# Expert weight loads without a surplus pass, router products first, turned attention weights copied first

### What is the reference?

```python
def moe(h, lp):
    t = h.reshape(-1, shp[-1])                     # 384 tokens
    s = jax.nn.sigmoid((t @ lp['w_router']).astype(F32))
    _, idx = lax.top_k(s + lp['b_router'].astype(F32), TOP_K)      # 4 of 32 experts
    ...
    hid = jax.nn.silu(jnp.einsum('td,edf->tef', t, lp['w_exp1'])) * jnp.einsum('td,edf->tef', t, lp['w_exp3'])
    routed = jnp.einsum('tef,efd->td', hid * gates[:, :, None], lp['w_exp2'])
    shared = (jax.nn.silu(t @ lp['w_sh1']) * (t @ lp['w_sh3'])) @ lp['w_sh2']
    return (routed + shared).reshape(shp)

def block_attn(q, k, v):          # one of the attention forms
    ...
    s = jnp.einsum('bhqd,bhkd->bhqk', qi, k).astype(F32) * scale
    p = jax.nn.softmax(s, axis=-1).astype(v.dtype)
    return jnp.einsum('bhqk,bhkd->bhqd', p, v)
```

### What was edited?

Three parts. The loop of further pairs loads the weights of its own pass at the head of the pass, in place of the next pass's weights; the loads ahead of the loop are dropped, and so are those that the last pass made for a pass that never comes. The counts waited for are lowered by one pass. In TensorE's program the shared expert's first step stands behind the router's second product, so two steps instead of three stand ahead of the third router product, and six instead of five behind it. On ScalarE, the copy of turned attention weights comes ahead of the projection's copy.

```diff
                         for i, (g, t) in enumerate(UNITS):
+                            b = i - LATE
+                            if 0 <= b < len(BATCHES):
+                                pt_evac(b)
                             proj_evac(u, g, t)
                             u += 1
-                            b = i - LATE
                             if b == -1:
...
-                            if 0 <= b < len(BATCHES):
-                                pt_evac(b)
                             if 0 <= b + 1 < len(BATCHES):
                                 exps(b + 1)
...
                         pairs = pairs_of(sp)
-                        es = [sp.value_load(unit_e[0:1, NE + i:NE + i + 1], min_val=0, max_val=NE - 1) for i in range(2)]
                         sp.wait_ge(S["up_mm"], FIRST - 1)
-                        for j in range(4):
-                            for i in range(2):
-                                more_up(sp, es[i], i, j).then_inc(S[f"more_up{j}"], 16)
                         sp.wait_ge(S["dn_mm"], FIRST - 1)
-                        for f in range(2):
-                            for i in range(2):
-                                more_down(sp, es[i], i, f).then_inc(S[f"more_down{f}"], 16)
+                        sp.sem_inc(S["more_used"], 4)
                         with sp.Fori(FIRST, pairs) as p:
-                            es = [sp.value_load(unit_e[0:1, bass.ds(2 * p + 2 + i, 1)], min_val=0, max_val=NE - 1) for i in range(2)]
+                            es = [sp.value_load(unit_e[0:1, bass.ds(2 * p + i, 1)], min_val=0, max_val=NE - 1) for i in range(2)]
                             for j in range(4):
                                 if j < 3:
                                     sp.wait_ge(S["more_used"], 4 * p - 4 * FIRST + j + 1)
                                 else:
-                                    sp.wait_ge(S["up_mm"], p + 1)
+                                    sp.wait_ge(S["up_mm"], p)
                                 for i in range(2):
                                     more_up(sp, es[i], i, j).then_inc(S[f"more_up{j}"], 16)
                             for f in range(2):
                                 if f == 0:
                                     sp.wait_ge(S["more_used"], 4 * p - 4 * FIRST + 4)
                                 else:
-                                    sp.wait_ge(S["dn_mm"], p + 1)
+                                    sp.wait_ge(S["dn_mm"], p)
                                 for i in range(2):
                                     more_down(sp, es[i], i, f).then_inc(S[f"more_down{f}"], 16)
 
-                        parts = sp.value_load(npairs[0:1, 1:2], min_val=64, max_val=16 * NMORE)
+                        parts = sp.value_load(npairs[0:1, 1:2], min_val=32, max_val=16 * NMORE)
...
                         back(0)
                         back(1)
-                        up(0, 0, 1)
                         pe.wait_ge(S["hT_v"], KC)
                         narrow(pe, 0, wn, hB_of(2), 2)
                         norm_turn(pe, xnB, 1, 1, LAST_NORM)
-                        up(0, 1, 3)
+                        up(0, 0, 2)
...
                         back(5)
-                        up(0, 3, 8)
+                        up(0, 2, 8)
...
-                        v(dve.tensor_scalar(npairs[:, 1:2], over[:, 5, 0:1], 32.0, 32.0, ALU.mult, ALU.add))
+                        v(dve.tensor_scalar(npairs[:, 1:2], over[:, 5, 0:1], 32.0, None, ALU.mult))
```

### What did one profiled run look like?

The page is one execution under the profiler, slowest core; times in us unless marked ns, Lnnn a source line. Parts: engine busy times, 40 slices in busy tenths (PEclk is TensorE's granted clock), DMA queues, the critical chain, the costliest instruction groups (busy, mean ns, idle before and its releaser), DMA issues. The chain is left out here.

```text
span 1313.3 us, 16356 instructions
## 1 busy us (share of the span) xinstructions
PE 1229.5 (94%) x6112; PEld 593.2 (45%) x6112; DVE 567.3 (43%) x1269; ACT 299.1 (23%) x665; POOL 128.8 (10%) x127
## 2 busy tenths in 40 slices
PE   4999999989999999999988998998989999999997
PEld 1443344456454444444444444556645444444443
DVE  0242323246655444444452442344765544444435
ACT  1301213342321111211113113335222111211111
POOL 0003100022101000000001130002210100000000
PEclk9999999999989999999998998998999999999999
DMA  9886664630149999999975321111015999999997
GB/s 385 330 327 267 261 240 168 245 103 17 65 171 419 422 421 423 422 422 422 407 289 210 118 85 60 65 64 69 17 64 200 421 422 424 422 423 422 422 397 262
DMA packets 50545, 354.27 MB, mean 270 GB/s; under 512 B 7950, under 2 KB 8846, under 8 KB 22302
## 3 DMA queue, kind: packets, MB, share of 16 engines
q1 hardware_dynamic: 42466, 332.85, 63.0%
q0 software_dynamic: 7712, 19.94, 4.2%
q10 hardware_dynamic: 290, 0.44, 0.1%
HBM read 353.69 MB, written 6.86 MB: 275 GB/s over the span
## 5 line engine op out<-in xcount | busy, mean ns | idle before, releaser
L863 PE MATMUL PS<-ring,hTa 128*128 128x512 f32 x672 | 304.0, 607 | 7.0 <-ACT hTa L327 6.4
L1776 PE MATMUL PS<-raw,hTa 128*32 128x512 f32 (+1 forms) x1472 | 240.8, 594 | 8.0 <-DMA raw<-in_w_up 7.9
L863 PEld LDWEIGHTS PS<-ring,hTa 128*128 128x128 f32 x672 | 126.6, 193 | 173.3 <-issue 166.0
L2076 DVE TENSOR_TENSOR big<-big,PS 128x512 f32<-128x512 f32 x192 | 123.3, 683 | 127.4 <-PE PS L1743 122.9
L1776 PEld LDWEIGHTS PS<-raw,hTa 128*32 128x32 f32 (+1 forms) x1472 | 72.5, 123 | 160.9 <-issue 146.8
L1782 PE MATMUL PS<-rawd,ring 128*32 128x512 f32 (+1 forms) x608 | 124.0, 597 | 0.5 <-ACT ring L1660 0.5
L1601 POOL DMA_INDIRECT hTa<-h_rows,idxi x38 | 38.0, 999 | 552.4 <-DVEq L1997 481.1
L1743 PE MATMUL PS<-yh,PTb 128*128 128x512 f32 x192 | 88.7, 462 | 0.2
L2086 DVE SCALAR_TENSOR_TENSOR ring<-PS,gs,ring 128x256 f32<-128x256 f32 x34 | 16.4, 484 | 155.1 <-ACT ring L1657 155.1
L1665 ACT ACTIVATE yh<-PS 128x1024 fp32r<-128x1024 f32 x34 | 34.8, 1024 | 193.3 <-PE PS L1743 185.8
L1743 PE MATMUL PS<-yl,PTb 128*128 128x512 f32 x192 | 75.8, 395 | 0.0
(11 more groups left out here) (332 smaller groups left out, 1447.4 us busy)
## 6 DMA issues: line engine op xcount, KB each, us to landing
raw<-in_w_up SPq DMA_DIRECT2D x64, 2048.0 KB, 18.0
rawd<-in_w_down SPq DMA_DIRECT2D x48, 1024.0 KB, 16.7
late<-in_w_ada SPq DMA_DIRECT2D x30, 1024.0 KB, 6.6
ring<-in_w_in SPq DMA_DIRECT2D x28, 1024.0 KB, 7.0
ring<-in_w_down SPq DMA_DIRECT2D x16, 1024.0 KB, 21.8
raw<-in_w_up SPq DMA_DIRECT2D x32, 512.0 KB, 9.3
gate<-in_w_ada SPq DMA_DIRECT2D x10, 1024.0 KB
ring<-in_w_out SPq DMA_DIRECT2D x8, 1024.0 KB, 4.9
```

The lines of the kernel that those rows point to most:

```text
L863: mm = pe.matmul(PS[:, proj_bank(u), :], hT[:, k, t * P:(t + 1) * P], ring[:, s, c * 512:(c + 1) * 512], start=(k == 0), stop=(k == 7))
L1776: mm = pe.matmul(PS[rows, 0, :], hTe[:, k, rows], raw[:, b, i, k, :], start=(k == 0), stop=(k == KC - 1))
L2076: return dve.tensor_tensor(at, at, PS[:, 6 + half, :], ALU.add)
```

### What were the times without the change?

| what | value |
|---|---|
| time, median of 3 runs | 1314.65 us (1313.45 to 1316.03) |
| the profiled execution | 1315.25 us, span 1313.3 us |
| TensorE busy (PE) | 1229.5 us, 94% of the span |
| VectorE, ScalarE, GpSimd busy | 567.3, 299.1, 128.8 us |
| HBM read | 353.69 MB |
| DMA while the expert pairs run | 422 GB/s, from the row of GB/s |
| issues of whole expert weights | 64 of 2048 KB (up), 64 of 1024 KB (down) |
| issues of pieces for further pairs | 32 of 512 KB (up), 16 of 512 KB (down) |
| ring<-in_w_in, median from issue to landing | 7.0 us |
| longest waits of TensorE | 11.4 us once at the start; 8.4 us in 18 waits for PT; 7.9 us in 12 waits for expert weights |

### Faster or slower?

Change in run time: -0.42%.

| | before | after |
|---|---|---|
| time, median of 20 runs each | 1315.04 us (1313.41 to 1320.02) | 1309.54 us (1305.62 to 1314.79) |
| profiled execution's span | 1313.3 us | 1309.3 us |
| HBM read | 353.69 MB | 341.11 MB |
| TensorE busy | 1229.5 us | 1231.7 us |

The ratio is 0.9958, with a 95% interval of 0.9947 to 0.9968: the kernel is 5.5 us faster (4.2 to 7.0 us), 0.42%.

The account below looks back on a forecast made before the run. TensorE was taken to bound the kernel, so only its idle time could be won: 4.5 + 2.5 = 7 us, less 0.5 us for batches the copy did not hinder, giving 1308.2 us, range 1304.0 to 1311.8.

Parts of the forecast that it names:

- the first term: Attention batches: turned tile copied first gives back 0.45 us in six 128-key and 0.2 us in twelve 384-key batches, about 4.5 us.
- term for the end of layer 0: End of layer 0: without surplus expert loads ahead, the next layer's weights land earlier and ScalarE restarts about 2.5 us earlier.
- The surplus of the last layer: Last layer: surplus loads are there too, but its stores wait for x, so nothing comes back.
- Loads of the further pair issued later: Further pair: loads wait for products ending at 1264.83 us, are needed from 1281.30 us, transfer takes 15 us and fits: 0 us.
- its strongest opposite case: Further pair's later loads leave TensorE waiting some 5 us in each of two layers, giving 1318 us; slower had 0.04.
- The router's products: Router: products come about one step earlier, but TensorE is busy until the next routing products, so 0 to 0.5 us.

### Why was the prediction right: the mechanisms held, the first term was too large and the second too small?

**The main cause.** The kernel became 5.5 us faster (ratio 0.9958, 0.9947 to 0.9968) because TensorE's idle time shrank at two places. At the start of layer 1 its wait fell from 6.4 us to 3.7 us, since the next layer's first weights no longer stood in the queue behind expert weights that nobody used. In the attention batches its waits for the first copied turned tile fell from 8.4 us to 6.2 us over 18 batches. Each alone, the first was measured at 3.3 us (ratio 0.9975, 0.9959 to 0.9992), the second at 2.5 us (0.9981, 0.9964 to 0.9997), the router's order at nothing (1.0002, 0.9985 to 1.0018). The three gains add up to 0.42%, which is the whole; with intervals of 0.16% on each side of every one, so close an agreement is chance.

**The sum: near, in part by luck.** The prediction was 1308.2 us, 6.5 us less than its 1314.65 us. Its term for the attention batches was 1.7 us too large and its term for the end of layer 0 some 1.2 to 1.8 us too small, and the two misses cancelled in the sum.

**Attention batches: right mechanism, term too large.** The prediction took 0.45 us for each of six batches with 128 keys and 0.2 us for each of twelve with 384 keys, which is 5.1 us, set down as about 4.5 us, and took off 0.5 us more for batches in which the copy was no hindrance: 4 us. The nine batches of layer 0 became 0.86 us shorter with this order alone and those of layer 1 1.41 us, 2.3 us in all. A single gain was nearly right, 0.38 us and 0.16 us. The count was wrong: only three batches of the first kind and seven of the second gain. In the other eight the transposes came later, in five because TensorE itself was 0.30 us late and in three because transposes for the modulation stood ahead of them, so that ScalarE had finished the projection's copy anyway. A row of a single batch was multiplied by the number of batches, although the total of 8.4 us over 18 waits already told that not all could be 0.73 us, and the rows of each batch, which would have told the two kinds apart, were not read. What the new order leaves is 0.33 to 0.35 us between the end of TensorE's transposes and its product, in all 18 batches, 6.2 us in sum.

**End of layer 0: right mechanism, term too small.** The prediction gave 2.5 us, from weights that land at 691.5 us while TensorE ends at 688.9 us, with the same pause between the last arrival and the restart. The wait fell by 2.7 us between the two profiles and by up to 3.5 us against other kernels with the old queue program, where it was 6.9 and 7.2 us. The prediction put nothing for what follows the wait: the first projection of layer 1 runs mostly at the lower granted clock and took 7.08 us before and 6.19 us after. From the layer's last work to the start of the second projection it is 14.61 to 14.99 us in the three kernels with the old queue program and 10.94 and 10.74 us in the two with the new one, so 3.7 to 4.3 us. The clock is part of that difference, and that it rises earlier because the wait is shorter is not shown. With all the surplus loads kept and only the next layer's weights issued ahead of the queue's wait for them, the wait was 4.5 us. So most of the shorter wait comes from the order of the queue, and the rest from surplus loads that no longer go ahead in it.

**The surplus of the last layer: right, no gain.** The change takes 12.6 MB from the traffic, half of it in the last layer. From layer 1's first expert pair to the first product of its last sums it is 265.89 us before and 266.09 us after: nothing.

**Loads of the further pair issued later: right, no cost.** The loads of the loop's pass now wait until the buffer is free. The prediction expected them to arrive in time, and its strongest opposite case was 5 us of waiting in each layer. The queue of the kernel after issues them so (timeline of the queue):

```profile
1262.55 7.43 SPq L1491 DMA_DIRECT2D raw<-in_w_up  x8
1270.29 6.89 SPq L1494 DMA_DIRECT2D rawd<-in_w_down  x4
```

and TensorE's chain in the same kernel shows the products that release them, the pair before, and the further pair:

```profile
1257.22 3.58 PE PS L1776 x16
1260.81 1.13 PE PS L1737 x4
1261.93 7.02 PE PS L1770 x32
...
1277.27 7.02 PE PS L1770 x32
...
1287.89 3.58 PE PS L1776 x16
```

The first release comes at 1260.80 us and the first load at 1262.55 us, 14.7 us ahead of the further pair. The prediction took this for the release of all pieces, and there it was too simple: the last pieces of the up weights also wait for the up products of the pair between, and those of the down weights for its down products, so the last of each were issued at 1269.6 and 1276.9 us. By the longest times to landing of these loads (9.8 and 9.1 us) they were there by 1279.4 and 1286.0 us, and the down products start at 1287.89 us, so the margin was about 2 us. The further pair's up products take 7.02 us and its down products 3.58 us, as long as those of the pairs before it, so no piece was late.

**The router's products: right, almost nothing.** The prediction gave 0 to 0.5 us, because TensorE is busy up to the next routing products whichever work comes first. With this order alone, the stretch from the section's start to the first expert pair is 0.30 us shorter in layer 1, and the time does not change. The 0.25 us in layer 0 are less than kernels with the old router order differ by there (47.06 to 48.36 us).

**What hid the sum.** The two profiled spans differ by 4.0 us, less than the medians do. The profile of before has a stretch of 9.9 us at a granted clock of 0.69 in layer 1, the profile of after one of 16 us at 0.68 in layer 0. The change did not bring them: the second begins before any changed instruction has run, and the kernel with the router's order alone has one like the first, 9.95 us at 0.70. The sum of the stage gains is 2.3 + 3.7 to 4.3 + 0.3 = 6.3 to 6.9 us, and the measured 5.5 us (4.2 to 7.0 us) agrees with it.

### What carries over to other kernels?

A wait that occurs many times must be read instance by instance before a gain is multiplied: the same line waited 0.73, 0.50 or some 0.34 us here, and only the first two kinds had something to give. A loop that loads ahead for its own next pass pays for its last loads in front of the next section's first loads; ask what stands behind them in the queue and who waits for that. Moving work among the steps of an engine that is busy all the while brought almost nothing here (0.3 us).

### What did the runs show of the hardware?

The profiles show two costs at a barrier of all engines. TensorE stands idle for 3.7 us or more at the start of layer 1, and it runs most of its first work there, and of the experts' section, at the lower of its two clocks, 1.2 GHz, before it goes to 2.4 GHz. In the stretches view of the kernel before, the first work of layer 1 and of layer 0's experts (the granted clock stands behind the busy times of the five engines, as a share of full speed, so that 0.50 is the lower clock all through):

```profile
695.30:701.50 6.20, 6.16 (x8) 2.59 (x9) 1.51 (x2) 2.06 (x4) 3.40 (x6) 0.56 0.96 347
363.50:369.60 6.10, 6.10 (x44) 3.80 (x45) 3.94 (x13) 2.33 (x4) 1.40 (x3) 0.50 0.74 250
```

and the same two places of the kernel after:

```profile
696.50:701.80 5.30, 5.28 (x8) 2.25 (x9) 1.51 (x2) 2.04 (x4) 3.39 (x6) 0.66 1.00 332
368.80:372.50 3.70, 3.67 (x40) 2.68 (x40) 3.60 (x10) 2.34 (x4) 0.74 (x2) 0.54 0.73 232
```

The slow stretch behind the barrier ahead of layer 0's experts lasted about 6.1 us in one profile and some 3.4 us in the other (0.54 over 3.70 us). That this has nothing to do with the router's order is shown by the kernel with the loads alone, whose stretch to the first expert pair is short as well (47.06 us). The Trainium skill, "TensorE: Matmul & The Clock Gate", Part 1, says that the point at which the clock goes up varies from run to run; these profiles agree, with 6.1 against some 3.4 us behind one barrier, and with 46.87 to 48.36 us for this stage in six kernels of nearly the same work.

This also sets how finely a time can be told here: the 20 runs of the kernel after lie between 1305.62 and 1314.79 us, 9.2 us apart, where the change is worth 5.5 us. A stage read from one instruction to another without a clock change inside it repeated within 0.02 us (111.26, 111.26, 111.27 and 111.26 us for the attention batches of layer 0 in the four kernels with the old copy order). For parts of 0.2% the trace decided; the intervals of the timed runs agree with it and could not have decided alone.
